# The first block of a two-block kernel in another order: keys first, values, pools and modulation among the attention's units

## The diff under test

The order of the first block is new. TensorE projects gates, convolution values, keys, the first modulation part, the sums of the keys, then queries, the mean of the convolution, the sums of the queries, the second modulation part and the variance of the convolution. The attention's values (two jobs) and the pool inputs (two jobs) are projected inside the attention loop, as are the modulation parts 2 to 5, the turning of the modulation and the first head pair's sum. The keys alone are normed as an array of 128 x 1024; the queries' sums go with one column for each head map and the tokens on the partitions, and the 128 x 16 reciprocals of their roots scale the rows of scores as the position term is added. The convolution's norm stands ahead of the loop, the pool sums inside it. The output projection runs its channels 2, 3, 0, 1 (pool and convolution) for all four outputs ahead of the heads' channels.

Six slots of 2 MB hold chunks in the first block instead of four; the two more lie in the scratch zone, and mixT takes the place of the normed x. The constants come in two transfers, a short early one and the rest later, x comes in two, and the router weights of both blocks come as one packed array in place of four strided loads. The host's packing of the constants and of w_in is reordered to fit. The moved functions windowed_means, conv_mean, conv_variance, turn_modulation and o_sum hold the same operations as before. The diff, cut to its core:

```diff
-    conv_sq, conv_rstd = sq[:, 1024:1024 + 2 * T], sq[:, 1536:1536 + T]
-    mixT = z.take(KD * T).rearrange("p (k t) -> p k t", k=KD)
+    conv_sq, conv_rstd = z.take(2 * T), z.take(T)
+    mixT = xn1.rearrange("p (k t) -> p k t", k=KD)
     sc = [z.take(2 * T).rearrange("p (m k) -> p m k", m=2) for _ in range(2)]
     aT = [z.take(T) for _ in range(2)]
+    slots1 = ring + [z.take(SLOT) for _ in range(2)]
...
+    rq = small[:, 432:448]
...
-    CHUNKS = [("in", j) for j in range(5)] + [("ada", j) for j in range(2 * n_ada)] + [("out", 0), ("out", 1)]
+    SLOT_OF = {("in", j): j for j in range(5)}
+    SLOT_OF |= {("ada", j): k for j, k in enumerate((5, 0, 1, 5, 0, 2, 1, 5, 0, 2, 3, 4))}
+    SLOT_OF |= {("out", 0): 1, ("out", 1): 5}
+    ring_order = (0, 2, 3, 1)
...
+        for t in range(NT):
+            s.dma_start(tokens(x, t), d["x"][0, t * P:(t + 1) * P, :]).then_inc(*x_in[t].mark(n=16))
+        s.dma_start(cols[:, 0:COLS_EARLY], d["cols"][:, 0:COLS_EARLY]).then_inc(*cols_in.mark(n=16))
+        for j in range(3):
+            load(("in", j), None, w1[j])
+        s.dma_start(cols[:, COLS_EARLY:], d["cols"][:, COLS_EARLY:]).then_inc(*cols_late_in.mark(n=16))
+        load(("in", 3), None, w1[3])
+        load(("in", 4), None, w1[4], KD * 256)
+        load(("ada", 0), None, d["w_ada_2"][0])
...
         s.dma_start(rows, d["rows"].broadcast_to([P, ROWS.n])).then_inc(*params_in.mark("rows", n=16))
-        s.dma_start(mask_f32, d["masks"]).then_inc(*mask_in.mark("masks", n=16))
+        s.dma_start(w_routes, d["w_routes"]).then_inc(*params_in.mark("routers", n=16))
         s.dma_start(pick_row[0:36, :], d["pick"]).then_inc(*params_in.mark("pick", n=16))
...
-        load(("in", 2), None, w1[2])
-        load(("in", 3), None, w1[3], KD * 256)
-        load(("in", 4), proj1.at("u", 1), w1[4])
-
-
-        freed = [proj1.at("q", 1), proj1.at("q", 5), proj1.at("q", 7), proj1.at("v", 1)]
-        for n in range(n_ada):
-            for c in range(2):
-                j = 2 * n + c
-                load(("ada", j), freed[j] if j < 4 else ada_mm.at(n - 2), d["w_ada_2"][j])
+        s.dma_start(mask_f32, d["masks"]).then_inc(*mask_in.mark("masks", n=16))
+
+
+        freed = [None, proj1.at("u", 1), proj1.at("k", 3), ada_mm.at(0), ada_mm.at(0), proj1.at("q", 3),
+                 ada_mm.at(1), ada_mm.at(1), ada_mm.at(2), ada_mm.at(2), proj1.at("v", 1), proj1.at("pin", 1)]
+        for j in range(1, 2 * n_ada):
+            load(("ada", j), freed[j], d["w_ada_2"][j])
         for nb in range(2):
-            load(("out", nb), ada_mm.at(n_ada - 2), d["w_out"][nb])
-
-
-        freed = [ada_mm.at(n_ada - 1)] * 2 + [out1_mm.at(0, 1), out1_mm.at(1, 1)]
+            load(("out", nb), ada_mm.at(3), d["w_out"][nb])
+
+
+        freed = [ada_mm.at(4), ada_mm.at(4), ada_mm.at(5), out1_mm.at(NT - 1, 0)]
...
+        def project(what, n):
+
+            name, j = {"u": (0, n), "gate": (0, 2 + n), "k": (1, n), "q": (2, n), "pin": (4, n)}[what]
+            b = bank1[what, n]
+            e.wait_ge(*slot_in[SLOT_OF["in", name]].at("in", name))
             take_bank(b)
-            mm_tokens(chunk("in", 4), lambda k, t=t: hT1[:, k, t * P:(t + 1) * P], 512, b).then_inc(*proj1.mark("v", t))
+            mm_channels(chunk("in", name, n=256 if what == "pin" else 512), j, rhs1, T, b).then_inc(*proj1.mark(what, n))
+            bank_left[b] = [u_out.at(n) if what == "u" else (qk_sq if what in "qk" else z_out).at(what, n)]
+
+        def project_values(t):
+            b = bank1["v", t]
+            e.wait_ge(*slot_in[SLOT_OF["in", 3]].at("in", 3))
+            take_bank(b)
+            mm_tokens(chunk("in", 3), lambda k: hT1[:, k, t * P:(t + 1) * P], 512, b).then_inc(*proj1.mark("v", t))
             bank_left[b] = [z_out.at("v", t)]
-
...
+        for what in ("gate", "u"):
+            for n in range(2):
+                project(what, n)
+        for n in range(HA):
+            project("k", n)
         modulation(0)
+
+        e.wait_ge(*qk_sq.at("k", HA - 1))
+        for n in range(2):
+            take_bank(2 + n)
+            e.matmul(banks[2 + n], Call("ones64"), sq[:, n * 512:(n + 1) * 512], start=True, stop=True).then_inc(*k_sums.mark(n))
+            bank_left[2 + n] = [k_var.at(n)]
+        for n in range(HA):
+            project("q", n)
+        conv_mean()
+
+        e.wait_ge(*qk_sq.at("q", HA - 1))
+        take_bank(4)
+        for t in range(NT):
+            for h in range(HA):
+                m = e.matmul(banks[4][:, t * 8 + 2 * h:t * 8 + 2 * h + 2], sq[:, (HA + h) * T + t * P:(HA + h) * T + (t + 1) * P], Call("ones64")[:, 0:P:64], start=True, stop=True)
+        m.then_inc(*q_sums.mark())
+        bank_left[4] = [q_var.at()]
+        modulation(1)
+        conv_variance()
 
 
         def scores(n):
...
-        between = {0: pool_branch, 1: conv_mean, 3: conv_variance, 5: conv_pointwise}
-        e.wait_ge(*qk_out.at(1))
-        e.wait_ge(*z_out.at("v", 1))
...
+        def filler(n):
+
+            if n == 0:
+                project_values(0)
+                conv_pointwise()
+            elif n == 1:
+                project_values(1)
+            elif n == 2:
+                project("pin", 0), project("pin", 1)
+            elif n == 3:
+                modulation(2)
+            elif n == 4:
+                modulation(3)
+            elif n == 5:
+                pool_branch()
+                modulation(4)
+            elif n == 6:
+                modulation(5)
+            elif n == 7:
+                turn_modulation()
+                o_sum(0)
+
+        e.wait_ge(*k_out.at())
+        e.wait_ge(*qk_sq.at("q", HA - 1))
         scores(0)
         for n in range(len(units)):
             if n + 1 < len(units):
                 scores(n + 1)
-            modulation(1 + n)
+            filler(n)
+            if n < 2:
+                e.wait_ge(*z_out.at("v", n))
             weigh_values(n)
-            if n in between:
-                between[n]()
...
+        def project_out(t, nb, ks):
...
+        e.wait_ge(*rest_out.at("pool", 1))
+        e.wait_ge(*rest_out.at("pointwise", 1))
+        for t, nb in ((0, 0), (1, 0), (0, 1), (1, 1)):
+            project_out(t, nb, (2, 3, 0, 1))
+            if (t, nb) == (0, 0):
+                o_sum(1)
         e.wait_ge(*attn_out.at(1))
...
+        for t in range(NT):
+            for nb in range(2):
+                project_out(t, nb, (4, 5, 6, 7)).then_inc(*out1_mm.mark(t, nb))
+                bank_left[2 * nb + t] = [x1.at(t, nb)]
...
+        e.tensor_scalar(qg, C("q_norm_g"), DH ** -0.5, C("k_norm_g"), ALU.mult, ALU.mult).then_inc(*v_step.step())
+        for n in range(2):
+            e.wait_ge(*k_sums.at(n))
+            e.tensor_scalar(sq[:, n * 512:(n + 1) * 512], banks[2 + n], 1.0 / DH, EPS, ALU.mult, ALU.add).then_inc(*k_var.mark(n))
+        for n in range(2):
+            e.wait_ge(*k_root.at(n))
+            e.reciprocal(sq[:, n * 512:(n + 1) * 512], sq[:, n * 512:(n + 1) * 512]).then_inc(*v_step.step())
         e.wait_ge(*v_step.last())
...
-        e.tensor_scalar(qg, C("q_norm_g"), DH ** -0.5, None, ALU.mult).then_inc(*v_step.step())
-        ms_bank = [2, 3, 4, 1]
-        for n in range(4):
-            e.wait_ge(*qk_sums.at(n))
-            e.tensor_scalar(sq[:, n * 512:(n + 1) * 512], banks[ms_bank[n]], 1.0 / DH, EPS, ALU.mult, ALU.add).then_inc(*qk_var.mark(n))
-        e.wait_ge(*qk_root.at())
-        step(e.reciprocal(sq, sq))
-        e.scalar_tensor_tensor(qkf[:, 0:4 * T], qkf[:, 0:4 * T], qg, sq[:, 0:4 * T], ALU.mult, ALU.mult).then_inc(*qk_out.mark(0))
-        e.scalar_tensor_tensor(qkf[:, 4 * T:], qkf[:, 4 * T:], C("k_norm_g"), sq[:, 4 * T:], ALU.mult, ALU.mult).then_inc(*qk_out.mark(1))
+        e.wait_ge(*qk_sq.at("k", HA - 1))
+        e.scalar_tensor_tensor(qkf[:, 4 * T:], qkf[:, 4 * T:], qg, sq[:, 0:4 * T], ALU.mult, ALU.mult).then_inc(*k_out.mark())
+
+
...
+        e.wait_ge(*q_sums.at())
+        e.tensor_scalar(rq, banks[4][:, 0:16], 1.0 / DH, EPS, ALU.mult, ALU.add).then_inc(*q_var.mark())
+        e.wait_ge(*q_root.at())
+        e.reciprocal(rq, rq).then_inc(*q_out.mark())
+        rstd(("conv",), banks[3][:, 0:T], conv_rstd, 1.0 / C_CONV, [rest_mm.at("variance")])
+        for j in range(2):
+            e.tensor_tensor(yc[:, j, :], yc[:, j, :], conv_rstd, ALU.mult).then_inc(*conv_normed.mark(j))
+
...
-                e.tensor_tensor(s2[:, mp, 0:nk], banks[b + mp][:, 0:nk], ali[:, h, T - nk:T], ALU.add).then_inc(*biased.mark(n, mp))
+                o = blk * 8 + 2 * h + mp
+                e.scalar_tensor_tensor(s2[:, mp, 0:nk], banks[b + mp][:, 0:nk], rq[:, o:o + 1], ali[:, h, T - nk:T], ALU.mult, ALU.add).then_inc(*biased.mark(n, mp))
...
+        e.wait_ge(*q_out.at())
+        e.wait_ge(*cols_late_in.at())
         bias_scores(0)
         for n in range(len(units)):
             if n + 1 < len(units):
                 bias_scores(n + 1)
             combine(n)
-            if n in between:
```

(107 more changed lines are left out.)

232 lines of the change are left out of this document (90 added, 142 removed).

## What the kernel has to compute

```python
def first_block(x, ...):
        h = rms_norm(x, attn_norm_g[l])
        z = h @ w_in[l]
        a_val, a_gate, p_in, q, k, v = jnp.split(z, splits, axis=-1)
        y_conv = conv_mixer(a_val, a_gate, conv_w[l], conv_b[l], conv_ln_g[l], conv_ln_b[l],
                            conv_pw_w[l], conv_pw_b[l])
        y_pool = pool_mixer(p_in, pool_w[l], pool_scale[l])
        q = rms_norm(q.reshape(b_, s_, DIFF_HEADS, 2, DIFF_HEAD_DIM), q_norm_g[l])
        k = rms_norm(k.reshape(b_, s_, DIFF_HEADS, 2, DIFF_HEAD_DIM), k_norm_g[l])
        ...
        o = diff_attention(q, k, v, lam, slopes)
        o = rms_norm(o, attn_sub_norm_g[l]) * (1.0 - lam_init)
        mix = jnp.concatenate([y_conv, y_pool, y_attn], axis=-1)
        x = x + mix @ w_out[l]
        hf = rms_norm(x, ffn_norm_g[l])
        x = x + hier_moe(hf, ...)

# diff_attention, for each block of 128 queries:
        s = jnp.einsum("bhmqd,bhmkd->bhmqk", qb, kb) * scale
        s = s - slopes[None, :, None, None, None] * dist
        s = jnp.where(tk <= tq, s, -jnp.inf)
        p = jax.nn.softmax(s, axis=-1)
        a = p[:, :, 0] - lam * p[:, :, 1]
        outs.append(jnp.einsum("bhqk,bhkd->bhqd", a, vb))

# modulation of the second block, which needs nothing of the first:
    m = jax.nn.silu(cvec) @ w_ada + b_ada
```

## The kernel as it stood

| | before |
|---|---|
| median of 3 runs | 1652.6 us (1651.35 to 1654.97) |
| the profiled execution | 1650.72 us, span 1648.9 us |
| TensorE (PE) busy over the span | 1478.8 us (90%) |
| VectorE (DVE) / ScalarE (ACT) busy | 486.1 / 281.7 us |
| first projection begins | 20.49 us |
| last projection (L721, values) ends | 85.33 us |
| the first scores (L797) begin | 117.65 us |
| output projection | 193.25 to 222.45 us |
| DMA, mean over the span | 214 GB/s |

### Its profile

How to read it: one execution, slowest core, us unless ns; L and a number is a source line. 1 busy time by engine, 2 the same in 40 slices (tenths; PEclk the granted TensorE clock), 3 DMA queues, 4 the chain that set the end, 5 groups by cost and what they waited for, 6 DMA issues and landing times.

```text
span 1648.9 us, 16545 instructions
## 1 busy us (share of the span) xinstructions
PE 1478.8 (90%) x6910; PEld 899.5 (55%) x6910; DVE 486.1 (29%) x1027; ACT 281.7 (17%) x569; POOL 104.6 (6%) x95
## 2 busy tenths in 40 slices
PE   6946668999959999999999898995899999999995
PEld 4714337778734666477645777864434434344331
DVE  1653323101131372263560111314121222212223
ACT  2023112000031213211221232001111111111111
POOL 0000000000002341242100000000000000000000
PEclk9979678999979999999999999996999999999998
DMA  8449220877751202222112223346799999999970
GB/s 307 181 153 402 108 102 1 301 260 258 266 192 51 103 0 102 66 88 103 51 51 102 103 92 113 106 150 254 316 419 428 425 426 427 426 428 427 426 337 27
DMA packets 31357, 353.63 MB, mean 214 GB/s; under 512 B 7308, under 2 KB 7692, under 8 KB 9008
## 3 DMA queue, kind: packets, MB, share of 16 engines
q1 hardware_dynamic: 31280, 352.53, 54.0%
HBM read 351.47 MB, written 1.05 MB: 214 GB/s over the span
## 4 chain that ended last, share of the span: by engine, by line
PE 86%; DVE 8%; ACT 2%; DMA 2%; issue 1%; SPq 0%; DVEq 0%; ACTq 0%
PE bank L715 17%; PE bank L1293 13%; PE bank L721 8%; PE bank L954 7%; PE bank L1315 7%; PE bank L1197 5%; PE bank L1269 4%; PE bank L968 3%; PE bank L1036 3%; PE bank L1327 2%; PE bank L1043 2%; PE bank L1071 2%; PE bank L1185 2%; DVE zone L1574 1%; PE bank L783 1%
## 5 line engine op out<-in xcount | busy, mean ns | idle before, releaser
L715 PE MATMUL bank<-zone,ring 128*128 128x256 f32 (+1 forms) x992 | 289.5, 454 | 1.6 <-ACT zone L1952 1.0
L715 PEld LDWEIGHTS bank<-zone,ring 128*128 128x128 f32 x992 | 190.9, 193 | 98.3 <-issue 78.3
L721 PE MATMUL bank<-ring,zone 128*128 128x512 f32 x288 | 125.9, 598 | 5.1 <-DVE small L1494 5.1
L1293 PE MATMUL bank<-ring,zone 128*64 128x512 f32 x544 | 119.2, 594 | 0.0
L954 PEld LDWEIGHTS bank<-zone,ring 128*128 128x128 f32 x1024 | 115.5, 192 | 3.4 <-issue 3.4
L954 PE MATMUL bank<-zone,ring 128*128 128x128 f32 x1024 | 115.6, 275 | 0.0
L1293 PE MATMUL bank<-zone 128*64 128x512 f32 x480 | 105.2, 593 | 0.0
L721 PEld LDWEIGHTS bank<-ring,zone 128*128 128x128 f32 x288 | 55.1, 192 | 73.6 <-issue 68.1
L1197 PE MATMUL bank<-zone,ring 128*128 128x256 f32 x384 | 84.2, 379 | 0.0
L1293 PEld LDWEIGHTS bank<-ring,zone 128*64 128x64 f32 x544 | 38.3, 137 | 74.0 <-issue 74.0
L1197 PEld LDWEIGHTS bank<-zone,ring 128*128 128x128 f32 x384 | 72.4, 190 | 9.6
(11 more groups left out here) (321 smaller groups left out, 1506.4 us busy)
## 6 DMA issues: line engine op xcount, KB each, us to landing
ring<-w_up_dram SPq DMA_DIRECT2D x32, 2048.0 KB, 10.0
ring<-w_in_dram SPq DMA_DIRECT2D x24, 2048.0 KB, 8.4
ring<-w_down_dram SPq DMA_DIRECT2D x22, 2048.0 KB, 15.1
ring<-w_gate_dram SPq DMA_DIRECT2D x18, 2048.0 KB, 11.4
zone<-w_down_dram SPq DMA_DIRECT2D x18, 2048.0 KB, 16.3
zone<-w_up_dram SPq DMA_DIRECT2D x16, 2048.0 KB, 15.5
zone<-w_gate_dram SPq DMA_DIRECT2D x14, 2048.0 KB, 12.1
ring<-w_ada_dram SPq DMA_DIRECT2D x12, 2048.0 KB, 8.8
```

What stands on the lines that cost most here:

```text
L715: m = e.matmul(banks[b][:, 0:n], w[:, k, j * P:(j + 1) * P], rhs(k), start=(k == 0), stop=(k == KD - 1))
L721: m = e.matmul(banks[b][:, 0:n], lhsT(k), w[:, k, 0:n], start=(k == 0), stop=(k == KD - 1))
L1293: m = e.matmul(banks[n][cs, :], moe.hgp[q % 2][:, k, cs], w[c][:, k, :], start=(k == 0), stop=(k == KD - 1), tile_position=(0, c * SLOTS))
```

## A guess before measuring

TensorE's queue was to bound the kernel: projections to about 74 us, loop (66 plus about 8) to 148, output projection (29.20) to 177 instead of 222.45, the rest shifting whole: 45 to 46 us less, 1607 us, range 1596 to 1620.

## On the chip

Change in run time: -2.9%.

The changed kernel takes 1604.56 us (median of 4, 1602.63 to 1606.25) against 1653.78 us (median of 4, 1651.35 to 1655.23): ratio 0.9706, 95% interval 0.9691 to 0.9721, 49.2 us less. The profiled executions have spans of 1600.8 and 1648.9 us, 48.1 us apart.

What follows compares the result with a forecast made beforehand.

Steps and rivals of the forecast that it cites:

- The wait before the first scores: From the last projection's end (85.3 us) to first scores (117.65 us), TensorE has about 9 us of work and otherwise idles.
- The first stretch of projections: Ahead of the loop: 12 jobs, 41.4 us, plus some 14 us of modulation, sums, mean and variance; ends about 74 us.
- The keys' norm hides behind the queries' projection: Before the loop: keys' norming follows the convolution, ends near 69 us with half the reciprocal, hidden behind the queries.
- The start: At kernel start: short constants replace most of an 8.22 us wait, about 2.5 us earlier; projections begin near 18 us.
- The loop: Attention loop: 66 us of work plus about 8 us of waits (first unit, modulation weights 10 and 11), ending near 148.
- The fillers: Inside the attention loop: TensorE's work includes values at 13.8 us and pool inputs at 6.9 us.
- The weight wait: In the old loop TensorE waits 16.48 us for modulation weights; six slots and earlier loads take most of it away.
- The output projection: After the loop: 29.20 us, starting at once as its first half covers the heads' roots; ends near 177, not 222.45.
- The clock: Old idle stretch before first scores has granted clock 0.53; the opposing case gives the loop's short matmuls half the clock.
- The strongest way to the other side: Half clock and late weights nearly double the loop's 66 and output projection's 29 us: about 1665 us; slower's chance 0.02.
- Everything later shifts whole: Behind the output projection: all is released by x, runs the same operations and shifts whole; gain 45 to 46 us.

## Afterwards

### Why the prediction came out as it did

The prediction was 1607 us, 45 to 46 us less, with a range of 1596 to 1620 us; measured were 1604.56 us and 49.2 us. The main cause of the gain is the one it named: TensorE's queue used to stand idle behind norms and roots of VectorE and ScalarE, and the new order gives it work there. From the first projection to the end of the output projection TensorE was idle for 49.2 us before and for 12.0 us after. The earlier loads and six slots, put into the old order alone, brought 9.3 us by the medians (1650.23 to 1640.91 us) and 10.4 us at the end of the output projection. The order, on top of them, has the other 39.4 us there; the new order with the old loads was not run.

Point by point:

- **The wait before the first scores.** It said that the 32 us between the last projection and the first scores, with 9 us of work in them, would be filled. The old order had 8.99 us of work in 32.32 us, and the same in 32.30 us with the new loads; the new order has no idle time up to its first scores. With both queries and keys normed late again, as whole arrays, the output projection ended 12.9 us later, and with the queries' array alone 6.2 us later.
- **The first stretch of projections.** Its 12 jobs of 3.45 us, 41.4 us, took 43.3 us (29.52 for the first eight, 13.81 for the queries' four); the two modulation parts, sums, mean and variance took 12.9 instead of 14 us. The two errors nearly cancel: the stretch ended at 75.17 us, and it had said 74.
- **The keys' norm hides behind the queries' projection.** It put the end near 69 us, and the last product ends at 69.05 us.
- **The start.** It took 2.5 us for the shorter early constants, and 1.5 us came (20.49 to 18.97 us). The constants are there 2.9 us earlier, but ScalarE's first table load of 1.28 us, which used to run during the wait (at 0.74 us), now stands behind it (at 6.68 us). That is a mis-sized term: the load's place in ScalarE's queue was not looked at.
- **The loop.** 66 us of work and 8 us of waits were forecast, 56.95 and 11.95 us measured: 68.9 instead of 74 us. Values and pool inputs took the 21 us forecast. The four modulation parts took 18.4 instead of 14.6 us, as two of them ran at a lower clock (5.7 and 5.35 us). All the rest, the units' own matmuls and the small ones, took 17.1 us and not 30.6: the 2.7 us for each unit counted waits as work (its own matmuls are near 1.7 us), and the small ones were nearer 6 than 9 us. The waits stood only in small part where they were put, 2.4 us in the first unit and 0.3 us at the last modulation weights; the others were short ones for ScalarE and VectorE in nearly every unit, the longest 2.7 us in the fourth. Work 9 us too high and waits 4 us too low cancel in part, which is luck. The 5.1 us left over are more than the whole error: the output projection ended at 172.6 us, not at 177, as the first scores came 1.2 us late.
- **The fillers.** With values and pool inputs ahead of the loop again, the output projection ended 8.1 us later. Up to the first modulation part of the loop TensorE idled for 8.35 us instead of 4.26, and its matmuls took 4.1 us longer at a lower clock; behind it the weights came later by the same 8 us.
- **The weight wait.** It called the 16.48 us of a transfer on the chain TensorE's wait. Halving the bytes of the modulation in the old kernel, which removes the wait, moved the end of the output projection by 9.6 us only. In the changed kernel TensorE waits 0.3 us for weights in the loop; it had said that most of the wait would go. But they come just in time: in all five kernels with the new order the last modulation part begins 24.5 to 24.7 us after the first one in the loop has ended, and 24.2 us of that, in the changed kernel, run from asking for the last four chunks to their landing. (In two of them the profile names ScalarE and not a transfer for TensorE's wait there, so the two came out about even.) Two of these four could have been asked for earlier, as their slots were free at 96 and 106 us and not only at 111.2; no run tries it.
- **The output projection.** It said that the first half would cover the heads' roots and 29.20 us would follow at once. It took 28.54 us with no idle time; run whole after the heads' norms, 10.85 us with 1.11 us of work stand ahead of it.
- **The clock.** The strongest way to the other side was half clock in the loop's short matmuls. It came for two modulation parts, as said, but the granted clock in the loop is 0.93 where it had been 0.83. (The 1665 us given for that way does not follow from its terms: another 66 and 29 us on 1607 us would be near 1700.) Over the whole stretch the clock rose from 0.86 to 0.97 of the full 2.4 GHz (the old stretch ahead of the output projection had been at 0.50, the lower level of 1.2 GHz), and TensorE's busy time fell by 11.1 us. Nearly all terms of the forecast were durations at full clock, so this gain is inside its sum, though it was not named as one.
- **Everything later shifts whole.** It did within 1.7 us: 1426.45 us behind the output projection before, 1428.19 us after.

The parts, undone one by one, come to 12.9 us (both norms late), 8.1 us (values and pools first) and 11.6 us (output projection whole, without 5.5 us lost ahead of it to a lower clock and the weights that it made late), 32.6 of the order's 39.4 us. The last 6.8 us, which hold the convolution's norm ahead of the loop and what the clock gains over several parts, were not run by themselves, and that the parts add up is not shown.

### What to carry to other kernels

In a kernel whose engines each run a queue in order, list what each wait of the busiest engine is for, and which independent work could stand there; a norm in front of a product is worth moving first, because one operand's norm can run while the other is projected, and a factor for each row can be put on the result, as 16 columns instead of 1024. Keep independent matmuls for the places where short chains between other engines would leave TensorE idle, and not in a block. Split a last projection by the inputs that come late. Do not read the size of a wait from a DMA row on the chain: one was 16.48 us for what was worth 9.6 us (TensorE's own waits for weights said 6.9 us), and one in the changed kernel 22.90 us while TensorE was mostly busy. Such a row says what comes next: when TensorE reached the release of the slots 8.0 us later, the weights came 8.1 us later. And look at the order in a load queue: a load that could start stands behind one that waits, here for 15 us in one case and 5 us in another.

### What the runs showed of the hardware

GpSimd's cast of the level masks, 128 x 896 float32 to uint8, took 0.93 us before and 18.0 us after, with the same operands. Both rows are of the timelines, before and then after:

```profile
22.63 0.93 POOL L2314 CAST level_mask<-zone 128x896 uint8<-128x896 f32 x1 [21.33 <-DMA zone<-masks_dram]
```

```profile
42.54 18.00 POOL L2414 CAST level_mask<-zone 128x896 uint8<-128x896 f32 x1 [41.09 <-DMA zone<-masks_dram]
```

In the first, VectorE ran nothing between 20 and 26 us. In the second, the masks land during the convolution, 60 instructions of VectorE from 35.91 to 59.76 us with two inputs each in the scratch zone, and the cast ends 0.8 us behind them, at 60.54 us; VectorE's 60 take 23.85 us in all, against 23.83 us before. In all six kernels whose masks land there the cast took 17.7 to 19.0 us, and in the two whose masks come at 22 us 0.93 us. The Trainium skill's page "SBUF — State Buffer", section "SBUF: two separate sides", says that GpSimd and VectorE share a pair of ports as an exclusive lock, which an instruction of VectorE with two SBUF inputs takes too, against one of GpSimd that reads SBUF. The trace agrees with that, 18.0 us and not 0.93; that the lock held over the whole row of instructions is read from the ends of the two and was not tested apart. Nothing waited for the masks, so it cost no time here.

The granted clock differed between kernels whose TensorE instructions are the same up to that point: one values' projection was at 1.00 (7.08 us) in the changed kernel and at 0.74 (9.64 us) in the one with the output projection whole, with TensorE busy 8.84 and 9.73 of the 10 us, and 7.63 and 7.62 of the 10 us before. A difference of a few microseconds between two kernels can come from this, with what it delays: here 5.5 us were lost ahead of the first instruction that the edit had moved.
